# The opening of a decoder layer on 8 cores: G_all ahead of the second token block's squares, hT of two blocks by two engines, products and transposes interleaved, another order of DMAs

## The chip, the cores and the metric

The kernel runs on the 8 cores of one Trainium2 chip. Each core has a matrix engine (TensorE, PE in the profile), VectorE (DVE), ScalarE (ACT), GpSimd (POOL) and SyncE (SP), which only issues DMAs here, and 16 DMA engines that all queues share. The metric is the device time of the slowest core, in microseconds. Every core does the same program on its own data: one prompt sequence of 2048 tokens and 16 sample sequences of 4 tokens.

## The reference

A layer of a decoder is computed for a prompt group and a sample group, which share the weights.

```python
def layer(x, c, ...):
    shift, scale, gate = split(silu(c) @ w_ada + b_ada, 3)
    h = rmsnorm(x, g_pre) * (1.0 + scale) + shift
    conv_val, conv_glu, conv_gate, z, xbc, dt_raw, m_conv, m_ssm = split_cols(h @ w_in, IN_SIZES)
    u = conv_val * sigmoid(conv_glu)
    u, new_conf_buf = causal_dwconv(u, conf_buf, conf_dw_w, conf_dw_b)      # 31 taps
    u = silu(layernorm(u)) * silu(conv_gate)
    branch_conv = u @ w_conf_out
    ...                                       # Mamba-2 branch on z, xbc, dt_raw
    merged = sigmoid(m_conv) * branch_conv + sigmoid(m_ssm) * branch_ssm
    return x + gate * rmsnorm(merged @ w_o, g_post), new_conf_buf, new_ssm_buf, new_h
```

The change lies in the first three lines and in `u`: the modulation from `c`, the normalised and modulated tokens `h`, and the gated product of two projections.

## The kernel before, in words

**The opening.** The prompt has 16 tiles of 128 tokens, taken in four blocks of four tiles, and the 64 sample tokens are a block of their own. PE first multiplies silu(c) by eight pieces of w_ada, 1 MB each (`ada`, L445); ACT copies the rows out (`row`, L909), PE turns them (`turn`, L466), and DVE makes modT (shift and scale, L1244) and from it G_all = (1 + scale) g_pre (L1247). For each token block k, DVE squares and sums four tiles (`square`, L1146), POOL takes the power -1/2 (`rms`, L1537 and L1539), DVE scales the tiles to xn (`normal`, L1155), PE transposes them in four quarters of two 128-row pieces each (`pro`, L479), and ACT writes hT = G_all * xn^T + shift from PSUM (`pro`, L864, two activations to a quarter). The quarters use three PSUM banks in turn, so quarter r waits until quarter r-3 has been read out.

**The products.** `vg(n)` (L502) multiplies one token tile by the value and the gate columns of half the channels: 16 matmuls of 512 columns, two PSUM banks, which alternate between even and odd n. n = 0 to 16 are the first half of the channels (weights wv0), n = 17 to 33 the second (weights wv1). ACT takes the sigmoid (`glu`, L873), DVE multiplies (`glu`, L1190) into one of four buffers ust. SP writes that tile to DRAM (`write_u`, L1794, four DMAs in rows of 256 bytes), from where it is read back in another order for the convolution. `vg(n)` waits for the DVE product of tile n-2, and DVE's product of tile n waits until the DMAs of tile n-4 have landed, as both use one buffer.

**What sets the order.** Every engine runs a list written out by hand. PE: ada 0 to 7, turn, pro(0), and then for k = 0 to 3 pro(k+1) and the four products of block k. ACT has the same order. DVE: squares and scaling of block 0, of block 1, then modT, G_all, and the products with the squares and the scaling of later blocks between them. SP: small constants, w_ada 0 to 2, the tiles of block 0, w_ada 3 to 7, the tiles of blocks 1 and 2 (a tile of block 2 overwrites one of block 0 and waits for its scaling), the sample tokens, block 3 and the writes of ust. POOL issues the DMAs that convert float32 to bf16: wv0 when w_ada 6 has landed (L1543), then rms(0) to rms(3), and behind these wv1 (L1572) and the old convolution rows st_cs (DRAM to DRAM, L1574), and later the convolution's weights Tc (L1552). Each queue is worked off in its own order. After vg(16) come the projection of dt (L508, L511), the second half of the channels and the convolution, and all the rest of the layer.

Of the kernel before, what the change touches and what calls it, by code (L numbers as in the profile page):

```python
# [80 lines left out]
def build_pass(known):  # L81
# [222 lines left out]
    wada_in, x_in, w_in_, wo_in = ring("wada_in", 12), ring("x_in", 8), ring("w_in", 2), ring("wo_in", 2)  # L304
    ka_in, vg_in, gt_in, tc_in = tally("ka_in", 16), ring("vg_in", 2), ring("gt_in", 4), ring("tc_in", 2)
    ud_out, u4_in, cs_in, up_out = ring("ud_out", 4), ring("u4_in", 3), tally("cs_in", 16), ring("up_out", 2)
# [120 lines left out]
    def bcall(t, u, width):  # L427
        g, s = divmod(u, 4)
        return t[:, 4 * s:4 * s + 4, 4 * g:4 * g + 4].unsqueeze(3).broadcast_to([128, 4, 4, width])

    def chunk(u, c):
        a = 512 * (u % 4) + 128 * c
        return slice(a, a + 128)

    with nc.Block() as block:

        @block.tensor
        def _(e):
# [31 lines left out]
            def pro(k):  # L470
                if k < NB:
                    e.wait_ge(*dve_done["xn", k, 3])
                    for q in range(4):
                        r = 4 * k + q
                        if r >= 3:
                            e.wait_ge(*act_done["hT", r - 3])
                        for kc in (2 * q, 2 * q + 1):
                            for i in range(4):
                                ins = e.transpose(psb(4 + r % 3)[:, (kc % 2) * 512 + i * 128:(kc % 2) * 512 + i * 128 + 128],  # L479
                                                  xn[k % 2][:, i, kc * 128:(kc + 1) * 128], identb)  # L480
                        ins.then_inc(*pe_done.up("xt", k, q))
# [8 lines left out]
            def vg(n):  # L490
                h, i = tile(n)
                a, np_ = rows(i)
                if h == 0:
                    e.wait_ge(*(act_done["hT", i // 4 * 4 + 3] if i < 16 else dve_done["hTs"]))
                if n in (0, 17):
                    e.wait_ge(*vg_in[h].total())
                if n >= 2:
                    e.wait_ge(*dve_done["u", n - 2])
                w = wv[h].rearrange("p (j k c) -> p j k c", j=2, k=8)
                for j in range(2):  # L500
                    for kc in range(8):
                        ins = e.matmul(ps[2 * (n % 2) + j][0:np_, :], lhsT=hT[:, kc, a:a + np_], rhs=w[:, j, kc, :], start=(kc == 0), stop=(kc == 7))  # L502
                ins.then_inc(*pe_done.up("vg", n))
# [100 lines left out]
            pro(0)  # L604
            for k in range(4):
                pro(k + 1)
                for i in range(4 * k, 4 * k + 4):
                    vg(i)
            vg(16)
# [240 lines left out]
        def _(e):  # L850
# [5 lines left out]
            def pro(k):  # L856
# [3 lines left out]
                for q in range(4):  # L860
                    r = 4 * k + q
                    e.wait_ge(*pe_done["xt", k, q])
                    for kc in (2 * q, 2 * q + 1):
# [51 lines left out]
            pro(0)  # L915
            for k in range(4):
                pro(k + 1)
                for i in range(4 * k, 4 * k + 4):
                    glu(i)
            glu(16)  # L920
# [214 lines left out]
        def _(e):  # L1135
# [15 lines left out]
            def normal(k):  # L1151
                e.wait_ge(*pool_done["rs", k])
                e.wait_ge(*dve_done["ss", k])
                for i in range(4):
                    e.tensor_scalar(out=xn[k % 2][:, i, :], in0=xt[4 * (k % 2) + i], scalar1=ssx[:, 2, i:i + 1], scalar2=32.0, op0=ALU.mult,  # L1155
                                    op1=ALU.mult).then_inc(*dve_done.up("xn", k, i))

            def square_s():
                e.wait_ge(*xs_in_["x"])
# [78 lines left out]

            for k in range(2):
                for i in range(4):  # L1240
                    square(k, i)
                normal(k)
            e.wait_ge(*pe_done["turn", 0])
# [4 lines left out]
                                   in1=prm[:, PC_GPRE:PC_GPRE + 8].unsqueeze(2).broadcast_to([128, 8, 17]),  # L1248
                                   op0=ALU.add, op1=ALU.mult).then_inc(*dve_done.up("G_all"))
            for k in range(4):  # L1250
                for i in range(4):
                    glu(4 * k + i)
                    if k < 2 and i < 2:
                        square(k + 2, 2 * i)
                        square(k + 2, 2 * i + 1)
# [4 lines left out]
                    if k == 2 and i == 2:  # L1260
                        normal_s()
                    if k == 3 and i == 0:
                        hidden_s()
# [257 lines left out]
        def _(e):  # L1521
# [20 lines left out]
            for j in range(2):  # L1542
                e.dma_start(out=wv0[:, 4096 * j:4096 * j + 4096], in_=w_vg[0, :, 4096 * j:4096 * j + 4096]).then_inc(*vg_in[0].up(j))  # L1543

# [23 lines left out]

            for k in range(4):
                rms(k, 128)  # L1570
            for j in range(2):
                e.dma_start(out=wv1[:, 4096 * j:4096 * j + 4096], in_=w_vg[1, :, 4096 * j:4096 * j + 4096]).then_inc(*vg_in[1].up(j))  # L1572
            for h in range(2):
                e.dma_start(out=ud[h, :, :, 64:82, :].rearrange("c t b g -> (c t) (b g)"),  # L1574
                            in_=st_cs[h].rearrange("c t b g -> (c t) (b g)")).then_inc(*cs_in.up(h))
            rms(NB, 64)
            e.wait_ge(*pe_done["xt", 3, 3])
# [200 lines left out]
        def _(e):  # L1778
# [43 lines left out]
            for i in range(3, 8):  # L1822
                ada(i)
            for k in range(1, 3):
                for i in range(4):
# [249 lines left out]
```

## Time and profile before

| | us |
|---|---|
| median of 3 runs | 1512.85 (1510.84 to 1514.83) |
| the profiled execution | 1511.81 |
| its span on the slowest core (core 6) | 1509.7 |
| spans of the eight cores | 1497.0 to 1509.7 |
| PE busy | 1348.7 (89% of the span) |
| first product vg(0) begins | 75.71 |
| vg(16) ends, projection of dt begins | 159.92 |

The span runs from the first to the last instruction of a core; the profiled time has 2.1 us around it. All stretches below are microseconds from the span's start on core 6. PE's busy share counts its matmuls with modelled ends. The granted clock of PE is given as a share of 2.4 GHz, so 0.50 is 1.2 GHz. In the rows on DMA queues, q0 is the queue that POOL issues to and q1 the one of SP.

### The profile page before, as it was taken

What the parts mean: (1) busy time and instruction counts of PE and PEld (TensorE: products, weight loads), DVE (VectorE), ACT (ScalarE), POOL (GpSimd) and SP (SyncE); (2) the same over time, 40 slices, a digit from 0 to 9 for tenths busy, and PEclk for the clock granted to TensorE, in tenths of its full rate; (3) what the DMA queues carried; (4) which work ended last, traced back from release to release, by engine and by line L of the source; (5) the groups of instructions that cost most, each with busy time, mean ns of one, the idle gap of its engine ahead of it and who ended that gap; (6) DMA issues with size and microseconds to landing.
All of it is one profiled execution on the core that took longest, in us unless ns stands there. A gap on an engine that the chain in (4) does not pass through costs nothing.

```text
span 1509.7 us, 29156 instructions; the slowest of 8 cores (1497.0 to 1509.7 us)
## 1 busy us (share of the span) xinstructions
PE 1348.7 (89%) x8604; PEld 666.9 (44%) x8604; DVE 775.6 (51%) x1511; ACT 750.8 (50%) x1476; POOL 571.9 (38%) x605
## 2 busy tenths in 40 slices
PE   5486889885889999999999999999998999999997
PEld 2243444543544444444444444444443444444443
DVE  1251586867225756667575676857666112111133
ACT  1242552645646667667676767767665111111143
POOL 1010340500045555465564556556463001222255
PEclk9798999897899999999999999999999999999999
DMA  9929646232321524526153262513324823223146
GB/s 281 252 30 138 132 74 157 45 57 42 112 49 30 126 62 96 125 52 159 28 119 90 71 149 52 140 42 91 93 58 102 259 43 98 43 52 68 22 160 245
DMA packets 125519, 152.64 MB, mean 101 GB/s; under 512 B 29374, under 2 KB 105406, under 8 KB 121242
## 3 DMA queue, kind: packets, MB, share of 16 engines
q1 hardware_dynamic: 112410, 104.70, 23.1%
q0 software_dynamic: 12960, 46.08, 18.7%
q8 instruction: 78, 1.28, 0.4%
q14 instruction: 71, 0.58, 0.1%
HBM read 155.76 MB, written 43.95 MB: 132 GB/s over the span
## 4 chain that ended last, share of the span: by engine, by line
PE 68%; DVE 7%; DMA 6%; issue 6%; POOL 6%; ACT 5%; SPq 1%; DVEq 0%; ACTq 0%; POOLq 0%
PE ps L649 17%; PE ps L786 11%; PE ps L789 7%; PE ps L645 5%; PE ps L502 5%; PE ps L844 4%; PE ps L570 3%; DMA xt<-xp 3%; DMA ud<-ust 2%; PE ps L682 2%; POOL Dg L1615 1%; PE ps L752 1%; PE ps L457 1%; POOL yg L1745 1%; DVE bst L1219 1%
## 5 line engine op out<-in xcount | busy, mean ns | idle before, releaser
L649 PE MATMUL ps<-hT,rb 128*128 128x512 bf16 x1536 | 365.6, 381 | 26.1 <-ACT xact L978 15.9
L649 PEld LDWEIGHTS ps<-hT,rb 128*128 128x128 bf16 x1536 | 136.4, 98 | 215.1 <-issue 78.4
L1060 ACT ACTIVATE sgc<-ps 128x512 f32<-128x512 f32 (+1 forms) x80 | 40.8, 522 | 234.3 <-PE ps L789 231.3
L502 PE MATMUL ps<-wv,hT 128*128 128x512 bf16 (+1 forms) x544 | 126.3, 393 | 13.5 <-DVE ust L1190 13.5
L645 PE MATMUL ps<-xpad,Dg 128*128 128x512 bf16 x512 | 122.7, 382 | 6.1 <-POOL xpad L1623 4.5
L1634 POOL TENSOR_TENSOR Hd<-HT,dt_all 128x256 f32<-128x256 f32 x128 | 87.8, 686 | 100.9 <-DVE HT L1359 100.6
L1740 POOL TENSOR_TENSOR xdtd<-xdt,dt_all 128x1024 bf16<-128x1024 bf16 x32 | 60.9, 1902 | 169.9 <-DVE xdt L1484 169.9
L1355 DVE TENSOR_TENSOR ytmp<-ps,dt_all 128x256 f32<-128x256 f32 x128 | 54.0, 422 | 134.0 <-PE ps L699 132.4
L786 PE MATMUL ps<-yn,rc 128*128 128x512 bf16 x512 | 115.7, 379 | 0.0
L1347 DVE SCALAR_TENSOR_TENSOR MT<-ps,cbm 128x512 bf16<-128x512 f32 x128 | 87.7, 686 | 53.1 <-ACT ps L988 46.4
L973 ACT ACTIVATE xpad<-ps 128x512 bf16<-128x512 f32 x128 | 76.3, 596 | 62.0 <-PE ps L649 50.0
L1454 DVE TENSOR_TENSOR sgc<-ps,sgc 128x512 f32<-128x512 f32 (+1 forms) x40 | 23.2, 597 | 147.0 <-ACT sgc L1060 147.0
L978 ACT ACTIVATE xact<-ps,KF 128x512 bf16<-128x512 f32 x128 | 83.6, 687 | 18.0 <-PE ps L645 8.8
L1760 POOL TENSOR_TENSOR merged<-merged,sgc 128x512 bf16<-128x512 bf16 (+1 forms) x40 | 40.0, 1010 | 130.2 <-DVE sgc L1454 130.2
L502 PEld LDWEIGHTS ps<-wv,hT 128*128 128x128 bf16 (+1 forms) x544 | 54.2, 101 | 79.5 <-issue 23.3
L1745 POOL TENSOR_TENSOR yg<-yg,zs 128x1024 f32<-128x1024 f32 x32 | 68.0, 2125 | 31.3 <-DVE yg L1372 31.3
L988 ACT ACTIVATE ps<-ps 128x512 f32<-128x512 f32 x128 | 74.0, 579 | 11.4 <-PE ps L682 10.7
L983 ACT ACTIVATE zs<-ps 128x512 bf16<-128x512 f32 x64 | 38.2, 597 | 80.7 <-PE ps L649 78.8
L786 PEld LDWEIGHTS ps<-yn,rc 128*128 128x128 bf16 x512 | 49.7, 98 | 58.5
L1567 POOL COPY U<-U 128x656 bf16<-128x656 bf16 x32 | 43.3, 1377 | 78.3 <-PE ps L570 36.1
L645 PEld LDWEIGHTS ps<-xpad,Dg 128*128 128x128 bf16 x512 | 45.0, 97 | 62.9 <-issue 17.8
L1065 ACT ACT_TABLE_LOAD x55 | 70.6, 1283 | 1.0
(259 smaller groups left out, 2587.8 us busy)
## 6 DMA issues: line engine op xcount, KB each, us to landing
h0f<-st_h SPq DMA_DIRECT2D x64, 256.0 KB, 4.5
o_hs<-h0f SPq DMA_DIRECT2D x64, 256.0 KB, 2.8
wa<-w_ada SPq DMA_DIRECT2D x12, 1024.0 KB, 15.8
rb<-w_wg POOLq DMA_DIRECT2D x8, 1536.0 KB, 11.4
xt<-xp SPq DMA_DIRECT2D x16, 512.0 KB, 20.5
h0T<-st_hT POOLq DMA_DIRECT2D x32, 256.0 KB, 4.7
ynd<-ynst SPq DMA_DIRECT2D x32, 256.0 KB, 2.2
yn<-ynd SPq DMA_DIRECT2D x4, 2048.0 KB, 21.3
```

The lines of the kernel that those rows point to most:

```text
L502: ins = e.matmul(ps[2 * (n % 2) + j][0:np_, :], lhsT=hT[:, kc, a:a + np_], rhs=w[:, j, kc, :], start=(kc == 0), stop=(kc == 7))
L645: ins = e.matmul(bank, lhsT=Dg[:, j, tap, :], rhs=xpad[u % 2][:, j, tap:tap + 512], start=(tap == 0), stop=(tap == 3))
L649: ins = e.matmul(bank, lhsT=w[:, kc, c0_:c0_ + 128], rhs=hT[:, kc, blk(s)], start=(kc == 0), stop=(kc == 7))
L786: e.matmul(bank, lhsT=w[:, cc, :], rhs=rhs, start=(cc == 0), stop=(cc == nk - 1))
L789: ins = e.matmul(bank, lhsT=w[:, nk + kc, :], rhs=hT[:, kc, blk(k)], start=(kc == 0), stop=(kc == 7))
L973: e.activation(out=xpad[u % 2][:, j, 3:515], in_=bank, func=AF.Copy).then_inc(*act_done.up("ev", "p", u, j))
L978: e.activation(out=xact[u % 2][:, j, :], in_=bank, func=AF.Silu, bias=prm[:, col:col + 1]).then_inc(*act_done.up("ev", "c", u, j))
L988: e.activation(out=ps[5 + c % 2], in_=ps[5 + c % 2], func=AF.Exp).then_inc(*act_done.up("E", n))
L1065: e.activation(out=wrm[:, j:j + 1], in_=epsb, func=AF.Exp if j else AF.Silu).then_inc(*act_done.up("wrm", n, j))
L1347: e.scalar_tensor_tensor(out=MT[c % 2], in0=v3(ps[5 + c % 2], 4), scalar=1.0, in1=cbm[:, c:c + 1, :].broadcast_to([128, 4, 128]), op0=ALU. ...
L1634: e.tensor_tensor(out=hq(Hd), in0=hq(HT[u // 4 % 2]), in1=bch(cdv, u, c, 64), op=ALU.mult).then_inc(*pool_done.up("Hd", n))
L1745: e.tensor_tensor(out=yg[(n - 1) % 2], in0=yg[(n - 1) % 2], in1=zs[(n - 1) % 2], op=ALU.mult).then_inc(*pool_done.up("yg", n - 1))
```

## The change

G_all is computed as soon as block 0 is scaled, ahead of block 1's squares. hT of blocks 0 and 1 is written by two engines: quarters 0 and 2 by ACT, quarters 1 and 3 by DVE (new function `hidden`, named in `HT_DVE`). The transposes of the next block stand after the second of a block's four products and not ahead of the first, on PE and on ACT alike. The two halves of wv0 have semaphores of their own, and the second is waited for only where it is read. SP holds the tiles of block 1, and all behind them, until the first half of wv0 has landed. POOL issues wv1 behind rms(1) and st_cs behind rms(2), no longer behind rms(3).

```diff
@@ PE @@
-                            e.wait_ge(*act_done["hT", r - 3])
+                            e.wait_ge(*(dve_done if r - 3 in HT_DVE else act_done)["hT", r - 3])
...
-                    e.wait_ge(*(act_done["hT", i // 4 * 4 + 3] if i < 16 else dve_done["hTs"]))
-                if n in (0, 17):
-                    e.wait_ge(*vg_in[h].total())
+                    if i < 8:
+                        e.wait_ge(*act_done["hT", i // 4 * 4 + 2])
+                        e.wait_ge(*dve_done["hT", i // 4 * 4 + 3])
+                    else:
+                        e.wait_ge(*(act_done["hT", i // 4 * 4 + 3] if i < 16 else dve_done["hTs"]))
+                if n == 17:
+                    e.wait_ge(*vg_in.total())
...
+                    if n == 0:
+                        e.wait_ge(*vg0_in[j][0])
...
             for k in range(4):
+                vg(4 * k)
+                vg(4 * k + 1)
                 pro(k + 1)
-                for i in range(4 * k, 4 * k + 4):
-                    vg(i)
+                vg(4 * k + 2)
+                vg(4 * k + 3)
@@ ACT @@
+                    if r in HT_DVE:
+                        continue
...
@@ DVE @@
+            def hidden(k):
+                for q in (1, 3):
+                    r = 4 * k + q
+                    e.wait_ge(*pe_done["xt", k, q])
+                    for kc in (2 * q, 2 * q + 1):
+                        ins = e.tensor_scalar(out=hT[:, kc, blk(k)], in0=psb(4 + r % 3)[:, (kc % 2) * 512:(kc % 2) * 512 + 512],
+                                              scalar1=G_all[:, kc, 0:1], scalar2=modT[:, kc, 0:1], op0=ALU.mult, op1=ALU.add)
+                    ins.then_inc(*dve_done.up("hT", r))
...
-            for k in range(2):
-                for i in range(4):
-                    square(k, i)
-                normal(k)
+            for i in range(4):
+                square(0, i)
+            normal(0)
...
+            e.wait_ge(*dve_done["G_all"])
+            hidden(0)
+            for i in range(4):
+                square(1, i)
+            normal(1)
             for k in range(4):
                 for i in range(4):
                     glu(4 * k + i)
+                    if k == 0 and i == 1:
+                        hidden(1)
...
-                    if k == 3 and i == 0:
+                    if k == 3 and i == 1:
                         hidden_s()
@@ POOL @@
-            for k in range(4):
-                rms(k, 128)
+            rms(0, 128)
+            rms(1, 128)
+            e.wait_ge(*pe_done["ada", 7])
             for j in range(2):
-                e.dma_start(out=wv1[...], in_=w_vg[1, ...]).then_inc(*vg_in[1].up(j))
+                e.dma_start(out=wv1[...], in_=w_vg[1, ...]).then_inc(*vg_in.up(j))
+            rms(2, 128)
             for h in range(2):
                 e.dma_start(out=ud[h, :, :, 64:82, :]..., in_=st_cs[h]...).then_inc(*cs_in.up(h))
+            rms(3, 128)
             rms(NB, 64)
@@ SP @@
             for i in range(3, 8):
                 ada(i)
+            e.wait_ge(*vg0_in[0][0])
             for k in range(1, 3):
                 for i in range(4):
                     x(k, i)
```

How the instructions stand on DVE from the last scaling of block 0 on; xt_85 to xt_88 are the tiles of block 1, xn_101 is their scaled form. Before:

```order
L1155 TENSOR_SCALAR xn_100<-xt_74,ssx 128x1024
L1146 SCALAR_TENSOR_TENSOR xn_101,ssx<-xt_85 128x1024 [waits x_in4]
L1146 SCALAR_TENSOR_TENSOR xn_101,ssx<-xt_86 128x1024 [waits x_in5]
L1146 SCALAR_TENSOR_TENSOR xn_101,ssx<-xt_87 128x1024 [waits x_in6]
L1146 SCALAR_TENSOR_TENSOR xn_101,ssx<-xt_88 128x1024 [waits x_in7]
L1155 TENSOR_SCALAR xn_101<-xt_85,ssx 128x1024 [waits pool_done,dve_done]
L1155 TENSOR_SCALAR xn_101<-xt_86,ssx 128x1024
L1155 TENSOR_SCALAR xn_101<-xt_87,ssx 128x1024
L1155 TENSOR_SCALAR xn_101<-xt_88,ssx 128x1024
L1244 TENSOR_TENSOR modT<-ps,KF 128x272 [waits pe_done]
L1247 SCALAR_TENSOR_TENSOR G_all<-modT,KF 128x136 [waits dve_done]
```

The same place now:

```order
L1169 TENSOR_SCALAR xn_100<-xt_74,ssx 128x1024
L1266 TENSOR_TENSOR modT<-ps,KF 128x272 [waits pe_done]
L1269 SCALAR_TENSOR_TENSOR G_all<-modT,KF 128x136 [waits dve_done]
L1177 TENSOR_SCALAR hT<-ps,G_all,modT 128x512 [waits dve_done,pe_done]
L1177 TENSOR_SCALAR hT<-ps,G_all,modT 128x512
L1177 TENSOR_SCALAR hT<-ps,G_all,modT 128x512 [waits pe_done]
L1177 TENSOR_SCALAR hT<-ps,G_all,modT 128x512
L1160 SCALAR_TENSOR_TENSOR xn_101,ssx<-xt_85 128x1024 [waits x_in4]
```

The two instructions of modT and G_all and the four that write hT quarters 1 and 3 stand ahead of block 1's squares, which wait for its tiles.

On PE, from the transposes of block 1 to the first products (wv_107 is wv0). Before:

```order
L479 MATMUL ps<-KB,xn_101 128x128 [waits dve_done,act_done]
L479 MATMUL ps<-KB,xn_101 128x128 x7
L479 MATMUL ps<-KB,xn_101 128x128 [waits act_done]
L479 MATMUL ps<-KB,xn_101 128x128 x7
L479 MATMUL ps<-KB,xn_101 128x128 [waits act_done]
L479 MATMUL ps<-KB,xn_101 128x128 x7
L479 MATMUL ps<-KB,xn_101 128x128 [waits act_done]
L479 MATMUL ps<-KB,xn_101 128x128 x7
L502 MATMUL ps<-wv_107,hT 128x512 [waits act_done,vg_in0]
L502 MATMUL ps<-wv_107,hT 128x512 x15
```

Now:

```order
L510 MATMUL ps<-wv_107,hT 128x512 [waits act_done,dve_done,vg0_in0]
L510 MATMUL ps<-wv_107,hT 128x512 x7
L510 MATMUL ps<-wv_107,hT 128x512 [waits vg0_in1]
L510 MATMUL ps<-wv_107,hT 128x512 x7
L510 MATMUL ps<-wv_107,hT 128x512 [waits act_done,dve_done]
L510 MATMUL ps<-wv_107,hT 128x512 x15
L481 MATMUL ps<-KB,xn_101 128x128 [waits dve_done]
L481 MATMUL ps<-KB,xn_101 128x128 x7
L481 MATMUL ps<-KB,xn_101 128x128 [waits act_done]
```

Two products (32 matmuls) stand ahead of the transposes of block 1, and the first of them waits for each half of wv0 where it reads it.

On POOL, around the loads of wv1 (wv_89). Before:

```order
L1537 TENSOR_SCALAR ssx<-ssx 128x4 [waits dve_done]
L1539 TENSOR_TENSOR ssx<-ssx,mhalf 128x4 [waits pool_done]
L1572 DMA wv_89<-w_vg 128x4096 x2
L1574 DMA ud<-st_cs 128x2304 x2
L1537 TENSOR_SCALAR ssx<-ssx 64x1 [waits dve_done]
```

Now:

```order
L1602 DMA wv_89<-w_vg 128x4096 [waits pe_done]
L1602 DMA wv_89<-w_vg 128x4096
L1566 TENSOR_SCALAR ssx<-ssx 128x4 [waits dve_done]
L1568 TENSOR_TENSOR ssx<-ssx,mhalf 128x4 [waits pool_done]
L1605 DMA ud<-st_cs 128x2304 x2
L1566 TENSOR_SCALAR ssx<-ssx 128x4 [waits dve_done]
```

wv1 stands two rms ahead of its old place, st_cs one.

## Rows read from the trace of the kernel before

**Rows 1.** The page, part 2: granted PE clock in tenths, 40 slices of 37.7 us.

```profile
PEclk9798999897899999999999999999999999999999
```

**Rows 2.** Chain that ended last, 0 to 200: start, us, what.

```profile
20.79 40.38 DMA xt<-xp
...
75.91 5.06 PE ps L502 x16
...
114.52 29.02 DMA ud<-ust
...
159.92 3.30 PE ps L508 x128
```

**Rows 3.** Timeline, 38 to 76: start, us, engine line operation, [idle before <-releaser].

```profile
38.69 1.07 POOL L1543 DMA_DIRECT2D wv<-w_vg  x2 [32.11 <-DMA wa<-w_ada]
...
50.07 1.15 PE L466 MATMUL ps<-KF,modR 17*128 17x17 f32 x16 [0.83 <-ACT modR L909]
51.16 1.51 PE L479 MATMUL ps<-KB,xn 128*128 128x128 bf16 x24
...
61.26 1.23 DVE L1146 SCALAR_TENSOR_TENSOR xn<-xt 128x1024 bf16<-128x1024 f32 x1 [2.67 <-DMA xt<-xp]
...
64.31 2.74 DVE L1155 TENSOR_SCALAR xn<-xt,ssx 128x1024 bf16<-128x1024 f32 x4 [1.81 <-POOL ssx L1539]
...
66.97 0.43 DVE L1244 TENSOR_TENSOR modT<-ps,KF 128x272 f32<-128x272 f32 x1
67.95 10.82 ACT L864 ACTIVATE hT<-ps,modT,G_all 128x512 bf16<-128x512 bf16 x16 [18.02 <-DVE G_all L1247]
```

**Rows 4.** Timeline of PE and of DVE, 92 to 180.

```profile
93.70 1.50 PE L479 MATMUL ps<-KB,xn 128*128 128x128 bf16 x24 [2.39 <-DVE xn L1155]
...
96.44 13.98 PE L502 MATMUL ps<-wv,hT 128*128 128x512 bf16 x64
...
128.87 0.40 PE L486 MATMUL ps<-KB,xns 64*128 64x64 bf16 x8
...
143.62 0.69 DVE L1190 TENSOR_TENSOR ust<-sgl,ps 128x512 bf16<-128x512 f32 x1 [15.87 <-DMA ud<-ust]
...
144.46 1.86 PE L502 MATMUL ps<-wv,hT 128*128 128x512 bf16 x4 [11.62 <-DVE ust L1190]
...
175.84 0.69 DVE L1295 TENSOR_SCALAR dt_all<-ps 128x512 f32<-128x512 f32 x1 [0.55 <-ACT dts L939]
...
177.43 0.41 DVE L1301 CAST cpt<-dt_all 128x512 bf16<-128x512 f32 x1
```

**Rows 5.** DMA queues, 43 to 58: packets, MB, share of 16 engines.

```profile
q0 software_dynamic: 259, 1.99, 80.6%
q1 hardware_dynamic: 273, 0.99, 20.6%
```

**Rows 6.** DMA queues, 60 to 64.

```profile
q1 hardware_dynamic: 395, 1.44, 103.4%
```

**Rows 7.** DMA queues, 127 to 137.

```profile
q0 software_dynamic: 270, 1.11, 96.7%
q1 hardware_dynamic: 266, 0.06, 4.7%
```

**Rows 8.** DMA issues in 38 to 39.2, 109 to 109.9, 112.3 to 116: KB each, us to landing.

```profile
wv<-w_vg POOLq DMA_DIRECT2D x1, 1024.0 KB, 14.1
...
wv<-w_vg POOLq DMA_DIRECT2D x1, 1024.0 KB, 12.0
...
ud<-ust SPq DMA_DIRECT2D x4, 32.0 KB, 24.8
```

**Rows 9.** DMA queues, 84 to 112.

```profile
q1 hardware_dynamic: 3888, 0.89, 19.7%
```

**Rows 10.** Windows: PE busy (instructions), PE clock, DMA share, GB/s.

```profile
55.00:60.00 5.00, 0.00 (x0) 0.51 0.97 235
...
70.00:79.00 9.00, 7.69 (x46) 0.50 0.49 133
```

More of the change, by code:

```diff
@@ L304, in build_pass @@
     wada_in, x_in, w_in_, wo_in = ring("wada_in", 12), ring("x_in", 8), ring("w_in", 2), ring("wo_in", 2)
-    ka_in, vg_in, gt_in, tc_in = tally("ka_in", 16), ring("vg_in", 2), ring("gt_in", 4), ring("tc_in", 2)
+    ka_in, vg0_in, vg_in, gt_in, tc_in = tally("ka_in", 16), ring("vg0_in", 2), tally("vg_in", 16), ring("gt_in", 4), ring("tc_in", 2)
     ud_out, u4_in, cs_in, up_out = ring("ud_out", 4), ring("u4_in", 3), tally("cs_in", 16), ring("up_out", 2)
@@ L429, in bcall @@
         return t[:, 4 * s:4 * s + 4, 4 * g:4 * g + 4].unsqueeze(3).broadcast_to([128, 4, 4, width])
+    HT_DVE = (1, 3, 5, 7)
     def chunk(u, c):
@@ L916, in _ @@
             for k in range(4):
+                glu(4 * k)
+                glu(4 * k + 1)
                 pro(k + 1)
-                for i in range(4 * k, 4 * k + 4):
-                    glu(i)
+                glu(4 * k + 2)
+                glu(4 * k + 3)
             glu(16)
@@ L1542, in _ @@
             for j in range(2):
-                e.dma_start(out=wv0[:, 4096 * j:4096 * j + 4096], in_=w_vg[0, :, 4096 * j:4096 * j + 4096]).then_inc(*vg_in[0].up(j))
+                e.dma_start(out=wv0[:, 4096 * j:4096 * j + 4096], in_=w_vg[0, :, 4096 * j:4096 * j + 4096]).then_inc(*vg0_in[j].up(0))
             def fetch(kind, i):
@@ L1567, in line_up @@
                 e.tensor_copy(out=U5[z % 2][:, :, 1:83], in_=U4[:, :, a:a + 8].rearrange("p b g -> p g b")).then_inc(*pool_done.up("ul", z))
-            for k in range(4):
-                rms(k, 128)
+            rms(0, 128)
+            rms(1, 128)
+            e.wait_ge(*pe_done["ada", 7])
             for j in range(2):
-                e.dma_start(out=wv1[:, 4096 * j:4096 * j + 4096], in_=w_vg[1, :, 4096 * j:4096 * j + 4096]).then_inc(*vg_in[1].up(j))
+                e.dma_start(out=wv1[:, 4096 * j:4096 * j + 4096], in_=w_vg[1, :, 4096 * j:4096 * j + 4096]).then_inc(*vg_in.up(j))
+            rms(2, 128)
             for h in range(2):
```

## The prediction

> **What bounds the kernel now.** Read the clock first: all five slices under 9 lie among the first eleven [rows 1], and the clock falls after pauses, so PE starves near the layer's opening. Then the chain of waits, from its start [rows 2]. For 40.38 us it is the loading of x, in fact two waits of DVE for block 1's tiles one behind the other; the first product begins only at 75.91. The second foreign piece is 29.02 us of a DMA ud<-ust; behind it PE works through to 159.92, where the 17 products of the first half end. So two things set the stage's end: the start of the products, and a gap of 11.62 us up to 144.46, where DVE waited 15.87 us for the buffer of tile 7 to be written out [rows 4]. Last the timeline [rows 3]: the modulation was turned by 51.2 and block 0 transposed by 52.7, yet modT began at 66.97, because DVE had squares and scaling of block 1 ahead of it, and their last tile came at 61.26. ACT waited 18.02 us for G_all. From 163 on the chain goes over PE, ACT and DVE, with no load that comes by an absolute time, so I count what the opening gains as gained at the end.
>
> **G_all earlier, hT by two engines.** modT can start at 51.35 instead of 66.97. From modT's start to the first ACT write is 0.98 us [rows 3], so ACT begins hT at 52.3. Of its 16 activations each took 10.82/16 = 0.68 us, a quarter 1.35. ACT does quarters 0 and 2 (to 55.0). DVE's form, a tensor_scalar from bf16 in PSUM, is not in the trace. Bounds: 0.41 (a 512-column cast from SBUF) to 0.69 (a 512-column tensor_scalar from float32 in PSUM) [rows 4]; I take 0.65, as the second is the nearer row, so a quarter 1.3. Quarter 3 is transposed after quarter 0 has left its bank (53.7, plus 0.8), and DVE ends it at 55.9; with 0.41 it would be 55.4. vg(0) can start at 56.0 instead of 75.7, if wv0 is there.
>
> **wv0 and block 1.** Per DMA engine a half of wv0 is 8 packets of 8 KB, a tile of x is 8 of 4 KB, xst 4, st_cs 16 of 4.6 KB, a tile of ud 32 of 256 bytes (rows of each DMA over 16 engines). In 43 to 58 both queues had work and served 259 against 273 packets: one for one [rows 5]. A wv packet cost 0.806*240/259 = 0.75 us, an x packet beside it 0.18, together 0.93. Alone an x packet cost 1.034*64/395 = 0.17 [rows 6]. The first half of wv0 landed 14.1 us after its issue [rows 8], of which 8*0.93 = 7.4 are packets and 6.7 start and end. Without x beside it: 38.7 + 6.7 + 8*0.75 = 51.4. SP then issues block 1, whose first packets I put at 53. Three of wv0's 16 packets are still to come; they and three of x take 2.8 us, the other 29 of block 1 4.9, and with 1.5 us to the semaphore the last tile lands at 62.2. Before it was 61.3 [rows 3]: held back for 10 us it comes 1 us later, since the same bytes go in another order. wv0's second half lands at 57, ahead of its reader at 59. Bounds of the hold: 0 (nothing idle) to 4 us (if SP's restart costs as much as POOL's start).
>
> **At nothing.** The split wait on wv0 hides behind vg(0)'s first eight matmuls; waited for in full it would cost the 1.3 us from 56.0 to wv0's landing. The sample block's hT, now behind product 13 on DVE, has its transposes by 131.5 and its first reader at 138. SP's added wait delays no write, as the first product comes 16 us later.
>
> **Two products ahead of pro(1).** vg(0) and vg(1) run from 56.0 to about 64. The clock was down to half in 55 to 60 and was still 0.50 in 70 to 79 [rows 10], where the first product took 5.06 us [rows 2] against 13.98/4 = 3.5 of a dense one [rows 4]; a restart after a pause costs 1.6, the first of two levels, 1.2 GHz, for its first half. Squares, rms and scaling from the last tile's landing to the last xn took 67.05 - 61.26 = 5.8 [rows 3]: xn(1) is ready at 68.1. Then pro(1), with ACT on alternate quarters: 3.4; vg(2) and vg(3) from 71.5 with one restart to 80.1, vg(4) and vg(5) to 87.0, pro(2) 2.7 [rows 4] to 89.7. hidden(1) on DVE (2.6 us) ends near 74.5, squares of block 2 near 77, with no one late.
>
> **What is late next: the buffers of ust.** DVE's product 4 waits for ud(0), and vg(6) for product 4. SP has ud(0) behind x(3,*) in its queue. x(2,*) and xst are through at 66.7. wv1 is issued when rms(1) is done, 65.1, and its packets start some 4.3 us later (of the 6.7), 69.4: ahead of before by 44 us, and in the middle of block 3's load. x(3,*) begins at 68 and has sent 8 packets of 32 by then. Now one for one: 16 wv1 packets and 16 of x take 16*0.93, to 84.3. st_cs is issued after rms(2), at 78.3, and is in line by 82.6, so q0 has no gap: 8 of st_cs at 0.967*160/270 = 0.57 [rows 7] with the last 8 of x at 0.18, to 90.3; the other 8 of st_cs with 8 of ud(0), at 0.57 and 0.03, to 95.1; then ud(0) is alone at 0.197*448/3888 = 0.023 us a packet [rows 9], 95.7, and 2.3 to land: 98. Product 4 is done at 98.7, vg(6) starts at 98.8 and not at 89.7. That wait of 9 us is new; still, vg(6) comes 4.5 us ahead of its old time (96.44 + 7.0).
>
> **The rest of the stage.** vg(6) with a restart to 103.9, vg(7) to vg(9) to 114.4, pro(3) 2.7, vg(10) to vg(13) to 131.1, pro(4) 0.4 [rows 4], vg(14) to vg(16) to 142.0. The old gap of 11.6 with its restart is gone, as wv1 and st_cs are through by 96; only the 16 packets of Tc stand beside the writes, near 120, and a tile's 32 packets get through them in 10 us, within the 14 that four buffers give. Before, the stage ended at 159.92: 17.9 us earlier. From both sides: 29 if ud(0) is not held, 11 if each unknown goes wrong. Profiled execution 1511.81 - 17.9 = 1493.9; it lay 1.04 under the median of the runs shown, so 1495.
>
> **A rule weighed.** In rows 7 the small ud packets went one for one with q0's (266 against 270), and tile 7's writes took 24.8 us to land [rows 8], which is that pace. The Trainium skill (DMA: Bandwidth & Descriptors, Queues, rings and completion order) says that each engine takes the queues in turn but drains a whole packet of some 9 to 17 descriptors before it switches. Were each ud row a descriptor of such a packet, ud(0) would pass in two to four turns and be in time, which is rival A; the trace's rows speak for one row at a time.
>
> **Rivals.**
> A, the writes are not held. ud(0) lands by 89.7. For it: ud writes cost almost nothing by themselves [rows 9]; and if st_cs comes some us later than I put it, q0 has a hole. Against: rows 7 and 8. Then vg(6) to vg(9) run 89.7 to 103.5, pro(3) to 106.2, the rest to 131: 29 us, 1484.
> B, the loads are slower than reckoned. SP's restart costs 4 us and not 1.5, so rms(1), wv1 and st_cs are 2.4 later; SP can't issue ud(0) until its full queue has drained, 2 to 3 more; packets in this stretch cost a tenth more, 2. Product 4 comes at 105: gain 11, 1502. For it: wv1's first half took 12.0 to land though hardly anything stood beside it [rows 8].
> C, slower. One mechanism: the writes of ust starve behind q0. ud(0) gets its first turn at 90.3; if it then needed the 29.02 us that tile 7 needed [rows 2], product 4 would come at 119.3 and the stage end 3.4 us later than before, 1516. It decides from a landing at 98 + 17.9 = 116. Against: tile 7 had wv1, st_cs and Tc, 48 packets an engine, beside it, while here 8 are left.
> D, the gain is given back before the end, because something later goes by the clock on the wall: 1512.85. Against: the chain has no such link.
>
> **How the numbers follow.** My forecast 0.60 (1490 to 1499), A 0.22, B 0.13, C 0.03, D 0.02. The time is 1495. The range reaches to A's and B's times with a us or two: 1483 to 1503. What a measurement of this kernel tells from no change is 0.3%, 4.5 us. Faster 0.60 + 0.22 + 0.13 = 0.95, same 0.02, slower 0.03.
>
> **What would show it.** First product at 56, G_all at 52; first half of wv0 landing 51 to 52; last tile of block 1 at 62; a wait of DVE L1213 on DMA ud<-ust at product 4, with PE idle some 9 us until about 99; no such wait at product 11; dt's projection at 142. The forecast is wrong if PE has no gap ahead of vg(6) (A), if the last tile of block 1 lands after 65 (B), or if the distance from dt's projection to the end is over 3 us off the 1349.8 of before.

## The result, and the profile after

The changed kernel takes 1498.43 us, the median of 4 runs (1497.21 to 1499.34), against 1513.84 for the kernel before; the ratio is 0.991 with a 95% interval of 0.9898 to 0.9922, that is 12 to 15 us faster. The forecast was 1495, with a range of 1483 to 1503. Ratios here and below compare undisturbed runs only; some medians hold a disturbed run, so the ratio is the figure to go by.

The page of the slowest core, which is now core 4: span, granted clock in tenths, and DMA share of the slices of 37.4 us.

```profile
span 1496.0 us, 29026 instructions; the slowest of 8 cores (1484.2 to 1496.0 us)
...
PEclk9979999996899999999999999999999999999999
DMA  9975446403122615336151452613334823233147
```

The slowest core was 6 before. Single cores moved by between 1.0 us (core 4) and 25.5 us (core 6), as each core's later stages take more or less time from one execution to the next. So I read means over the eight cores: spans of 1504.8 before and 1490.9 after, 13.9 less; the projection of dt began at 159.8 and now at 145.8, 14.0 less. All of the gain is made in the opening and none of it is lost later.

The chain that ended last in the changed kernel, 0 to 200: start, us, what. It answers to [rows 2].

```profile
11.42 27.72 DMA wa<-w_ada
39.67 10.57 DMA wv<-w_vg
51.73 12.52 DMA xt<-xp
64.34 1.25 DVE xn L1160 x2
...
72.42 30.72 DMA ud<-ust
103.23 0.70 DVE ust L1213
104.06 1.86 PE ps L510 x4
...
148.43 3.30 PE ps L516 x128
```

The 29.02 us of a write that ended at 143.62 have become 30.72 us of another write that ends at 103.23. The long piece is not gone; it is tile 0's write instead of tile 7's, 40 us earlier.

The timeline of DVE and of PE, to be held against [rows 3, 4].

```profile
51.90 0.44 DVE L1266 TENSOR_TENSOR modT<-ps,KF 128x272 f32<-128x272 f32 x1 [6.76 <-PE ps L468]
52.92 1.00 DVE L1177 TENSOR_SCALAR hT<-ps,G_all,modT 128x512 bf16<-128x512 bf16 x2 [0.18 <-PE ps L481]
...
64.34 1.23 DVE L1160 SCALAR_TENSOR_TENSOR xn<-xt 128x1024 bf16<-128x1024 f32 x1 [0.24 <-DMA xt<-xp]
...
103.23 0.69 DVE L1213 TENSOR_TENSOR ust<-sgl,ps 128x512 bf16<-128x512 f32 x1 [19.85 <-DMA ud<-ust]
```

```profile
56.66 7.14 PE L510 MATMUL ps<-wv,hT 128*128 128x512 bf16 x31 [1.57 <-DVE hT L1177]
70.38 3.72 PE L481 MATMUL ps<-KB,xn 128*128 128x128 bf16 x32 [6.58 <-DVE xn L1169]
...
90.98 0.61 PE L481 MATMUL ps<-KB,xn 128*128 128x128 bf16 x8 [0.89 <-ACT hT L876]
104.06 1.86 PE L510 MATMUL ps<-wv,hT 128*128 128x512 bf16 x4 [12.47 <-DVE ust L1213]
```

modT is made at 51.90 instead of 66.97 and the first product runs at 56.66 instead of 75.7. Then PE waits 6.58 us for block 1, and 12.47 us ahead of vg(6) because DVE's product 4 waits for the write of tile 0. vg(6) began at 103.3 before, on core 6, and begins at 104.06 now, on core 4: of the 19 us by which the first product is earlier nothing is left at this point. Over the eight cores it begins at 99.7 to 104.1 now, on the mean less than a us earlier than before. What the stage gains comes behind it, where the wait at product 11 is missing.

Windows of PE on core 4: busy, weight loads, other engines, then clock, DMA share, GB/s.

```profile
56.00:64.00 8.00, 7.01 (x31) 2.99 (x32) 3.80 (x6) 1.98 (x3) 0.00 (x0) 1.00 0.97 312
91.00:104.00 13.00, 0.59 (x8) 0.42 (x8) 0.77 (x2) 3.86 (x6) 0.00 (x0) 0.57 0.89 166
```

The granted clock is 1.00 (2.4 GHz) where PE starts its products, behind a pause of 1.57 us, and 0.57 on the mean of the stretch with the new gap of 12.47 us.

### The profile page after: what moved, and what is told of

It reads as the page before. It is cut to its first block, busy times and chain, and to the rows that moved or that the text cites. A ratio compares the mean times of both kernels' runs of the same rounds, so it can differ in the third digit from the quotient of the medians.

```text
span 1496.0 us, 29026 instructions; the slowest of 8 cores (1484.2 to 1496.0 us)
## 1 busy us (share of the span) xinstructions
PE 1328.2 (89%) x8462; PEld 665.8 (45%) x8604; DVE 779.3 (52%) x1519; ACT 745.4 (50%) x1468; POOL 567.5 (38%) x605
## 4 chain that ended last, share of the span: by engine, by line
PE 67%; DMA 7%; DVE 7%; issue 6%; POOL 6%; ACT 4%; SPq 1%; DVEq 0%; ACTq 0%; POOLq 0%
PE ps L659 17%; PE ps L796 11%; PE ps L799 7%; PE ps L510 6%; PE ps L655 5%; PE ps L854 4%; DMA wa<-w_ada 2%; DMA ud<-ust 2%; PE ps L578 2%; PE ps L692 1%; POOL Dg L1647 1%; DVE ynst L1413 1%; PE ps L459 1%; PE ps L762 1%; POOL yg L1777 1%
## 5 line engine op out<-in xcount | busy, mean ns | idle before, releaser
L659 PE MATMUL ps<-hT,rb 128*128 128x512 bf16 x1488 | 357.6, 381 | 32.8 <-ACT xact L992 14.0
L655 PE MATMUL ps<-xpad,Dg 128*128 128x512 bf16 x480 | 115.7, 381 | 10.2 <-POOL xpad L1655 4.5
L987 ACT ACTIVATE xpad<-ps 128x512 bf16<-128x512 f32 x128 | 76.3, 596 | 62.2 <-PE ps L659 47.2
L1596 POOL COPY U<-U 128x656 bf16<-128x656 bf16 x32 | 42.5, 1351 | 75.4 <-DMA U<-ud 49.7
```

Source lines behind the costliest of these rows:

```text
L655: ins = e.matmul(bank, lhsT=Dg[:, j, tap, :], rhs=xpad[u % 2][:, j, tap:tap + 512], start=(tap == 0), stop=(tap == 3))
L659: ins = e.matmul(bank, lhsT=w[:, kc, c0_:c0_ + 128], rhs=hT[:, kc, blk(s)], start=(kc == 0), stop=(kc == 7))
L987: e.activation(out=xpad[u % 2][:, j, 3:515], in_=bank, func=AF.Copy).then_inc(*act_done.up("ev", "p", u, j))
```

## Which part brought the gain: e1 and e2

**e1** is the kernel before with the order on GpSimd's queue alone.

```diff
-            for k in range(4):
-                rms(k, 128)
+            rms(0, 128)
+            rms(1, 128)
+            e.wait_ge(*pe_done["ada", 7])
             ...                                   # the two DMAs of wv1
+            rms(2, 128)
             ...                                   # the two DMAs of st_cs
+            rms(3, 128)
```

> The kernel before with one part of the change: on GpSimd's queue wv1 stands behind rms(1) and st_cs behind rms(2); G_all, hT, the products and SP are as before. My theory (the gain is the removed wait at tile 7's buffer, and all that the earlier first product brings is eaten by the wait of product 4 for ud(0), which ends with the loads at 98 to 104 whatever starts first): no wait of about 16 us at product 11, but one of 0 to 4 us at product 4, dt's projection at 146 to 148 instead of 159.9, and 13 us off the kernel, 1500. Rival (G_all and the interleaving bring the gain): under 4 us off, 1509 or more.

Measured: ratio 0.9907 (0.9891 to 0.9922), median 1497.13, the projection of dt at 146.3 on the mean of the cores. PE's timeline in e1 on its slowest core:

```profile
76.05 15.58 PE L502 MATMUL ps<-wv,hT 128*128 128x512 bf16 x64
94.03 1.50 PE L479 MATMUL ps<-KB,xn 128*128 128x128 bf16 x24 [2.40 <-DVE xn L1155]
...
129.54 17.56 PE L502 MATMUL ps<-wv,hT 128*128 128x512 bf16 x80
```

The first product is as late as before, no product waits for a write, and products 12 to 16 run in one piece. Moving wv1 and st_cs by themselves gives the whole gain of the change. The wait at product 4 that the expectation had at 0 to 4 us is not there.

**e2** is the changed kernel with G_all late.

```diff
+            for i in range(4):
+                square(1, i)
+            normal(1)
             e.wait_ge(*pe_done["turn", 0])
             ...                                   # modT, G_all, hidden(0)
-            for i in range(4):
-                square(1, i)
-            normal(1)
```

> The changed kernel with G_all put back behind the scaling of block 1; all else as changed. My theory: the first product begins at about 75 instead of 56.7, PE then has no gap ahead of vg(6), which starts at 103 to 105 as in the changed kernel, and the time is the changed kernel's within 2 us, 1498 to 1500. Rival (the early start is worth its 19 us minus the wait of 12.5): 6 us or more slower, 1504 or more.

Measured: ratio 0.9892 (0.9874 to 0.991), median 1496.56; dt's projection at 143.6. It is no slower than the changed kernel, and the two intervals overlap. On core 0:

```profile
73.47 9.48 PE L510 MATMUL ps<-wv,hT 128*128 128x512 bf16 x32 [1.36 <-DVE hT L1177]
82.79 1.50 PE L481 MATMUL ps<-KB,xn 128*128 128x128 bf16 x24
...
102.28 13.97 PE L510 MATMUL ps<-wv,hT 128*128 128x512 bf16 x64
```

The products begin 18 us later and PE has no long pause ahead of vg(6), which begins at 102.28. In the changed kernel the same 18 us are two waits. So G_all ahead, hT by two engines and the interleaving are worth nothing together in the changed kernel (e1 has none of them, and its ratio is 0.9907 against 0.991); a wait behind them takes what they give.

My theory had that wait ending at the same time whatever starts first, and this the traces do not bear out. In the packets of the traces the last row of tile 0's write is served at 96.4 to 100.5 in the changed kernel, at 85.3 to 88.6 in e1 and at 86.7 to 91.1 in e2. What differs is the issue of st_cs. It stands behind rms(2), rms(2) behind the squares of block 2, and these stand between the first products, so early products bring st_cs forward. POOL issues it at 76.2 to 79.5 in the changed kernel and at 88.0 to 92.6 in e1 and e2; here core 4 of the changed kernel and core 0 of e2:

```profile
79.32 1.39 POOL L1605 DMA_DIRECT2D ud<-st_cs  x2
```

```profile
90.86 1.74 POOL L1605 DMA_DIRECT2D ud<-st_cs  x2
```

In e2 wv1 is through by then and st_cs is not there yet, so that block 3 and tile 0's write have the engines nearly to themselves. In 86 to 92 on core 0 q0 has no packet at all:

```profile
q1 hardware_dynamic: 1480, 0.93, 56.0%
```

In the changed kernel st_cs follows wv1 without such a hole. The early start itself sets off the load that it then waits behind. This is read from the traces; a changed kernel with st_cs alone put later was not run.

## Why tile 0's write takes 30 us: e3 and e4

The two DMA queues on core 4 of the changed kernel, in 72 to 86 (wv1 beside block 3) and 90 to 97 (st_cs beside block 3): packets, MB, share.

```profile
q0 software_dynamic: 223, 1.70, 79.1%
q1 hardware_dynamic: 222, 0.84, 21.0%
```

```profile
q0 software_dynamic: 140, 0.57, 68.4%
q1 hardware_dynamic: 137, 0.50, 32.1%
```

As in [rows 5, 7] both queues get as many rows as each other, whatever the rows' length. The 137 packets of q1 in the second window have 0.50 MB, 3.6 KB each: they are block 3's rows, and not those of tile 0's write, which have 256 bytes. That write stands behind block 3 in SP's queue. Its 512 rows are served from 99.2 to 100.4 on core 4 (in 1.2 to 2.6 us on each core), when the loads are nearly through. The window 99 to 101:

```profile
q1 hardware_dynamic: 1098, 0.43, 80.3%
q0 software_dynamic: 30, 0.09, 21.7%
```

So most of the 30 us is block 3's tiles taking turns with wv1 and st_cs, and only the end is the write. If turns by row are the rule here, smaller rows on q0 must let SP's queue through.

**e3** loads wv1 and st_cs in quarter rows.

```diff
-            for j in range(2):
-                e.dma_start(out=wv1[:, 4096 * j:4096 * j + 4096], in_=w_vg[1, :, 4096 * j:4096 * j + 4096])...
+            for j in range(8):
+                e.dma_start(out=wv1[:, 1024 * j:1024 * j + 1024], in_=w_vg[1, :, 1024 * j:1024 * j + 1024])...
             for h in range(2):
+                for j in range(4):
+                    c = slice(576 * j, 576 * j + 576)          # of the 2304 columns of st_cs[h]
```

> The changed kernel with wv1 and st_cs loaded in DMAs of a quarter of the row each (2 KB and 1.15 KB written per row instead of 8 and 4.6 KB), 8 DMAs each instead of 2: the same bytes. Theory of turns by row (a queue with small rows gets one row for each row of the other queue): ud(0)'s rows wait a quarter as long for each turn, so ud(0) lands at 86 to 92 instead of 103, and PE's gap ahead of vg(6) shrinks from 12.5 to under 4 us: 1488 to 1492. Rival one (the bytes have to go through first, whatever the rows): ud(0) at 100 to 104, 1498. Rival two (a queue drains several rows in a turn): ud(0) moves by under 3 us either way.

Measured: ratio 0.9869 (0.9854 to 0.9884), median 1492.28; dt's projection at 138.4. In 72 to 90 on core 4:

```profile
q0 software_dynamic: 878, 1.61, 62.8%
q1 hardware_dynamic: 863, 2.17, 40.6%
```

Still one for one, 878 to 863, but a q0 row costs 0.628 * 288 / 878 = 0.21 us instead of 0.791 * 224 / 223 = 0.79, and q1 moves more bytes than q0. Product 4 comes at 90.2 to 96.5 instead of 98.8 to 103.2, and PE's gap is 3.3 to 5.2 us instead of 10.6 to 13.3. Block 3's last row is served by 87.2 on core 4 instead of 101.9. Tile 0's rows now do stand beside q0's, on core 4 from 86.2 to 94.1; in 86 to 94:

```profile
q0 software_dynamic: 608, 1.08, 92.5%
q1 hardware_dynamic: 601, 0.22, 16.1%
```

Product 5 now waits a little behind product 4 too, and on some cores product 6 (core 4 here):

```profile
96.54 0.69 DVE L1213 TENSOR_TENSOR ust<-sgl,ps 128x512 bf16<-128x512 f32 x1 [10.91 <-DMA ud<-ust]
101.48 0.69 DVE L1213 TENSOR_TENSOR ust<-sgl,ps 128x512 bf16<-128x512 f32 x1 [1.97 <-DMA ud<-ust]
```

The rival that only bytes count is refuted. The one that a queue drains several rows in a turn had tile 0 moving by under 3 us, and it moved by some 7; whether both queues might take long turns of equal length is weighed further down. The forecast of 86 to 92 for the landing was too early on five of the eight cores, and the time is at the upper end of the 1488 to 1492; how that divides between the loads' speed and the turns I did not settle.

**e4** has eight buffers ust for the first 17 tiles; the other four lie in a part of v that is free until the gates write it.

```diff
+    def ub(n):
+        return n % 8 if n < 17 else n % 4
```

> The changed kernel with eight buffers ust instead of four for the first 17 tiles, so that product 4 waits for no write. My theory: PE's gap ahead of vg(6) goes, and next the scaling of block 3 waits for its last tile at 92 to 97, which pro(3) meets late by 0 to 3 us; dt's projection at 134 to 138 instead of 142.7 to 148.4 and 10 us off the changed kernel, 1488. Rival (something else late at 100, such as the tile of block 3 or st_cs): under 4 us off, 1494 or more.

Measured: ratio 0.9855 (0.9833 to 0.9877), which is 1489.3 against the 1511.23 of before beside it; dt's projection at 138.9, 7 us earlier, not 10. By the ratios it is 8 us off the changed kernel. No product waits for a write. The next wait is for block 3's last tiles, as expected, but longer, 4.4 to 6.6 us of PE and not 0 to 3, and at another place: their squares stand on DVE ahead of product 6, so it is vg(8) that waits, before pro(3) is reached. On core 0:

```profile
101.86 1.23 DVE L1168 SCALAR_TENSOR_TENSOR xn<-xt 128x1024 bf16<-128x1024 f32 x1 [3.07 <-DMA xt<-xp]
```

```profile
103.84 6.48 PE L518 MATMUL ps<-wv,hT 128*128 128x512 bf16 x17 [5.67 <-DVE ust L1221]
```

Block 3's last tiles land at 97 to 103, in turns with the rows of wv1 and st_cs; DVE stands at them with product 6 behind, and PE with it.

## Both loads late again, in small rows: e5 to e8, e11

**e5** has small rows, and both loads behind rms(3) as before the change, with four buffers.

```diff
-            rms(0, 128)
-            rms(1, 128)
-            e.wait_ge(*pe_done["ada", 7])
+            for k in range(4):
+                rms(k, 128)
             ...                                   # wv1 and st_cs as in e3, one behind the other
```

> The changed kernel with wv1 and st_cs in DMAs of a quarter of the row each and both behind rms(3) again, where they were before the change; four buffers ust. Theory of turns by row: block 3's tiles land by 78 and ud(0) in time, as nothing of q0 is beside them; later each ud tile's 32 rows take 32 turns of some 0.2 us, 7 us, under the 13.8 us that four buffers give, so no product waits for a write. PE has only the gap ahead of pro(1), dt's projection comes at 131 to 135 and the kernel takes 1482 to 1487, 12 to 16 us under the changed one. Rival (the bytes beside the writes count, not the turns): the old wait of some 15 us at product 11 is back and the time is 1496 or more.

Measured: ratio 0.9855 (0.9837 to 0.9873), median 1491.52; dt's projection at 138.3. The gap ahead of vg(6) is gone and no wait of 15 us is back, but three products wait some 6 us each (core 5):

```profile
119.09 0.69 DVE L1213 TENSOR_TENSOR ust<-sgl,ps 128x512 bf16<-128x512 f32 x1 [5.90 <-DMA ud<-ust]
126.33 0.69 DVE L1213 TENSOR_TENSOR ust<-sgl,ps 128x512 bf16<-128x512 f32 x1 [6.56 <-DMA ud<-ust]
133.10 0.69 DVE L1213 TENSOR_TENSOR ust<-sgl,ps 128x512 bf16<-128x512 f32 x1 [6.08 <-DMA ud<-ust]
```

They come 7 us apart, which is the time of one tile's write beside the loads. My sum had compared one tile's 7 us with the 13.8 us of four buffers. That is the test for a single write; for a stream of them the 7 us stand against PE's 3.5 us a tile, and the queue grows. The expectation was 5 to 9 us too low; e9 tests this reason below.

**e6 and e7** undo one part each in e5: e6 puts G_all late (the edit of e2), e7 puts pro(k+1) ahead of the four products again on PE and ACT, and hidden(1) ahead of product 0 on DVE.

> The kernel of e5 with G_all put back behind the scaling of block 1. Here no write holds the products, so the early start should be worth its price: first product at 73 to 75 instead of 55, two products more behind pro(1), 8 to 11 us slower than e5: 1492 to 1496. Rival (G_all early is worth nothing anywhere, as e2 showed it in the changed kernel): within 2 us of e5.

> The kernel of e5 with the interleaving undone: pro(k+1) ahead of the four products of block k on PE and ACT, hidden(1) ahead of product 0 on DVE; G_all stays early and hT of two blocks by two engines. The first product then waits for block 1's scaling in spite of the early G_all: it starts at 71 to 74, and the time is that of e6 within 2 us, 7 to 10 us over e5. Rival (PE's order doesn't matter, G_all does): within 2 us of e5.

Measured: e6 0.9952 (0.9935 to 0.997), median 1506.12, 14.6 us over e5; e7 0.9949 (0.993 to 0.9968), median 1504.70, 13.2 over e5. The first product begins at 73.7 and 72.1 on the mean, against 55.5, and dt's projection at 151.9 and 149.7 against 138.3. Where block 3 and tile 0's write pass without q0 beside them, either part undone costs most of the early start, more than the 7 to 11 us I had expected. With all parts of the opening undone (e11 below, also small rows behind rms(3)) the ratio is 0.9978, so either part by itself leaves some 4 us of the 18 or 19 that e5 has over e11. G_all early is of little use without two products ahead of pro(1), and they without it.

**e8** is e5 without SP's wait for wv0 ahead of block 1's tiles.

> The kernel of e5 without SP's wait for the first half of wv0 ahead of block 1's tiles. Block 1's last tile lands at 60 to 61.5 instead of 61 to 64.3, wv0's second half at 60 instead of 57, where vg(0) reads it from about 59: the one gains 1 to 3 us, the other costs 1. Within 2 us of e5 either way. Rival (the hold is what lets the first product start): 4 us or more slower.

Measured: ratio 0.9852 (0.9834 to 0.987), median 1490.80, within a us of e5; dt's projection at 136.5, 1.8 earlier. On seven cores PE waits 2.9 to 4.8 us for wv0's second half and no longer 5 to 6.5 for block 1. The hold moves a wait and makes it a little longer; in the time no difference shows.

**e11** is the kernel before with nothing but the small rows.

> The kernel before with nothing changed but the size of the rows of wv1 and st_cs, in DMAs of a quarter row; all still behind rms(3). Theory of turns: tile 7's write no longer takes 29 us; the one wait of 15.9 us at product 11 becomes a few waits of up to 6 us, as in e5, and dt's projection comes at 152 to 155 instead of 159.8: 5 to 8 us off, 1505 to 1508. Rival (the bytes count, not the turns): within 2 us of before.

Measured: ratio 0.9978 (0.9967 to 0.9988), median 1507.62, so 2 to 5 us off by the interval, under the 5 to 8 expected; dt's projection at 153.2 on the mean, 6.7 earlier. The wait of 15.87 us [rows 4] is three smaller ones (core 1):

```profile
134.84 0.69 DVE L1190 TENSOR_TENSOR ust<-sgl,ps 128x512 bf16<-128x512 f32 x1 [5.37 <-DMA ud<-ust]
141.67 0.69 DVE L1190 TENSOR_TENSOR ust<-sgl,ps 128x512 bf16<-128x512 f32 x1 [4.75 <-DMA ud<-ust]
148.89 0.69 DVE L1190 TENSOR_TENSOR ust<-sgl,ps 128x512 bf16<-128x512 f32 x1 [6.53 <-DMA ud<-ust]
```

About 2 us of what the stage gained here did not reach the end: the mean span is 4.8 us shorter. In the trace PE waits on six of the eight cores 2.6 to 4.0 us behind the projection of dt for dtl, a result of DVE; the kernel before has no such wait over 2 us. What holds DVE there I did not trace.

## Versions that beat both kernels: e9, e10 and e12

**e9** is e5 with the eight buffers of e4, **e10** is e3 with them (small rows, loads early as in the change).

> The kernel of e5 with eight buffers ust for the first 17 tiles. In e5 products 11 to 13 still waited 6 us each. My theory of it: while wv1 and st_cs are loaded (some 25 us), a tile's 32 rows take about 7 us, and PE makes a tile every 3.5, so the writes fall behind by 3 to 4 tiles, which four buffers can't hold and eight can. Then no product waits, dt's projection comes at 131 to 134 on the mean of the cores instead of 138.3, and the time is 1483 to 1487. Rival (what e5 lacks is lost to the loads themselves, not to the buffers): within 2 us of e5.

> The changed kernel (wv1 behind rms(1), st_cs behind rms(2)) with both in DMAs of a quarter row, and eight buffers ust for the first 17 tiles. In e4 (full rows, eight buffers) PE waited 5.5 us for product 6, behind block 3's tiles, which landed at 97 to 102 as they took turns with wv1's 8 KB rows. With 2 KB rows they take the same number of turns at a quarter: landed by 80 to 85, no gap there, dt's projection at 132 to 135 on the mean instead of 138.9, 1484 to 1488. Rival (the bytes go first in any case): within 2 us of e4, 1489 to 1491.

Measured: e9 0.9858 (0.984 to 0.9877), median 1489.47, no better than e5 by the ratio, although dt's projection comes at 129.4, 8.9 us earlier. The backlog was held by the buffers as I thought, no product among the first 17 waits for a write, and then it came back one wait further on (core 1):

```profile
154.89 0.68 DVE L1220 TENSOR_TENSOR usp<-sgl,ps 64x512 f32<-64x512 f32 x1 [11.40 <-DMA o_us<-usp]
```

```profile
156.31 5.85 PE L518 MATMUL ps<-wv,hT 128*128 128x512 bf16 x16 [12.40 <-DVE ust L1221]
```

The sample tile's output o_us stands behind the writes in SP's queue and behind st_cs, and product 17 waits for the buffer usp, which o_us reads. From dt's projection to the end e9 takes 1351.8 us on the mean, against 1345.0 before. Here the projection of dt was earlier and the end was not: the stage mark alone would have told a gain that isn't there.

e10 has 0.9826 (0.9809 to 0.9844), median 1484.12; dt's projection at 130.2, and the mean span from there on is 1346.1, as before the change (1345.0). In 72 to 86 on its slowest core, core 3, the small rows let block 3 through:

```profile
q0 software_dynamic: 634, 1.16, 59.3%
q1 hardware_dynamic: 641, 1.93, 42.5%
```

**e12** is e10 without SP's wait for wv0.

```diff
             for i in range(3, 8):
                 ada(i)
-            e.wait_ge(*vg0_in[0][0])
```

> The kernel of e10 without SP's wait for wv0's first half ahead of block 1's tiles. PE's only gap left in e10 is the one ahead of pro(1), behind block 1's tiles: their last landed at 60.6 to 64.2 there. Without the hold it lands at 60 to 61.5 (e8), and wv0's second half at 60 instead of 57. If the gap ahead of pro(1) decides, 1 to 2 us faster than e10, 1482 to 1484; if the hold matters for the start, 2 us or more slower, 1486.

Measured: ratio 0.9792 (0.9772 to 0.9812), median 1479.89, the fastest of all: 31 us off the kernel before, some 18 off the changed one. That is 4 us under e10 by the medians, more than the 1 to 2 us expected, but the two intervals just overlap and in e8 the same edit showed nothing in the time. dt's projection comes at 128.0 instead of 130.2, as it came 1.8 earlier in e8.

| kernel | ratio to before | first product | projection of dt | mean span |
|---|---|---|---|---|
| before | 1 | 75.4 | 159.8 | 1504.8 |
| changed | 0.991 | 55.6 | 145.8 | 1490.9 |
| e1, loads early alone | 0.9907 | 75.4 | 146.3 | 1491.6 |
| e2, G_all late | 0.9892 | 73.5 | 143.6 | 1489.8 |
| e3, small rows | 0.9869 | 55.2 | 138.4 | 1483.7 |
| e4, eight buffers | 0.9855 | 55.6 | 138.9 | 1481.6 |
| e5, small and late | 0.9855 | 55.5 | 138.3 | 1484.6 |
| e6, e5 with G_all late | 0.9952 | 73.7 | 151.9 | 1497.2 |
| e7, e5 not interleaved | 0.9949 | 72.1 | 149.7 | 1498.0 |
| e8, e5 without the hold | 0.9852 | 55.1 | 136.5 | 1481.3 |
| e11, before with small rows | 0.9978 | 74.9 | 153.2 | 1500.0 |
| e9, e5 with eight buffers | 0.9858 | 55.0 | 129.4 | 1481.2 |
| e10, e3 with eight buffers | 0.9826 | 54.5 | 130.2 | 1476.3 |
| e12, e10 without the hold | 0.9792 | 54.7 | 128.0 | 1472.5 |

The columns in microseconds are means over the eight cores of each kernel's profiled execution.

## Why the prediction was right, and where it was off

**The start.** modT at 51.35, ACT's hT at 52.3, the first product at 56.0: measured 51.90, 52.89 and 56.66 on core 4, and 55.6 as the mean for the product. A quarter of hT on DVE was put at 1.3 us and took 1.0, nearer the lower bound. The first half of wv0 was put at 51.4 and landed at 50.24 on core 4, where the chain shows 10.57 us from 39.67.

**Block 1's tiles.** The last was put at 62.2 and landed at 64.3 on core 4 and 61.2 on core 6. The order of the bytes was right; on the slower cores everything was 1 to 2 us late from there on.

**The wait that comes next.** That product 4 would wait for tile 0's write and PE with it was the main step, and it is there on all eight cores. Its size was put too small: 98 for the landing, against a product 4 that starts at 98.8 to 103.2, 101.2 as the mean, and a gap of 9 us against 10.6 to 13.3. Of the sum behind it three terms were off on core 4.
- The start: wv1 was issued at 67.2 instead of 65.1, but its first row was served 1.8 us behind the issue and not 4.3, at 69.0 where the sum had 69.4. So the later issue explains nothing.
- The order: block 3 was to have sent 8 of its 32 packets on each engine by then. SP issued it at 68.21 and all of it was served behind wv1's first row, on every core. So it stands beside all 32 rows of q0 and not 24, and ud(0) has next to no turns beside st_cs. At the prices of the sum, 16 * 0.93 + 16 * 0.75 = 26.9 us from 69.4, that costs about a us.
- The price of a turn, the largest: from wv1's first row to st_cs's last, at 101.8, the 32 turns took 32.8 us, 1.02 each, where the sum had 0.93 and 0.75. Only a part of this is in the windows (14 * 16 / 223 = 1.00 us in 72 to 86, 7 * 16 / 140 = 0.80 in 90 to 97); the rest I can't place.

**The sum.** 17.9 us were forecast and 14.0 measured as the mean at dt's projection, 13.9 in the spans. The step that was mis-sized is the term for tile 0's landing. All its numbers came from core 6, and core 6 came out nearly as forecast, 142.7 against 142.0, but in part by luck: there wv1's first row was served at 66.0, 3.4 us earlier than in the sum, and the 32 turns took 31.4 us, 0.98 each, so that two errors cancel. The other cores were up to 5.7 us later, and the kernel's time is that of the slowest. B had this mechanism, slower loads, with 11 us; the truth lies between it and my case.

**Given back later.** The forecast that the chain has no link to the clock on the wall held for the changed kernel. It did not hold for every one of these: in e9 the same backlog met product 17.

**What it didn't say.** The sum had vg(6) 4.5 us ahead of its old time and the rest from the missing gap at product 11. It stopped one question short: what the four parts are worth one by one. e1 and e2 give the answer, all to the loads' new place and nothing to the rest. It did put the issue of st_cs at 78.3 (79.3 on core 4) and said under A that a later st_cs would leave q0 a hole; it did not ask whether the early products are what brings st_cs so early. The traces of e1 and e2 have that hole.

**The rule weighed.** Rival A hung on whole packets being drained in a turn, as the Trainium skill has it (DMA: Bandwidth & Descriptors, Queues, rings and completion order). Here the counts were equal: 223 to 222, 140 to 137, and 878 to 863 when q0's rows were a quarter as long. Equal counts alone would also fit long turns of equal length on both queues. The start of wv1 speaks against that: its first row was served at 69.0 on core 4, and 9 rows in one turn, the low end of what the Trainium skill gives as typical on that page, would by an estimate at 0.79 us a row have kept q1's rows away for some 7 us. In 71 to 76 they were not away:

```profile
q0 software_dynamic: 73, 0.60, 81.0%
q1 hardware_dynamic: 56, 0.23, 16.3%
```

For the rows as the profile counts them the measurement decides against turns of that length. The changed kernel itself says nothing on turns of the 256-byte rows, as tile 0's had few of q0's beside them; [rows 7] and e3 do.

## What to carry to other kernels

Here a queue of small rows beside a queue of large ones got one small row for each large one, so tiles of 4 KB rows and writes of 256-byte rows waited for many times their own bytes, and a write also waited for the tiles ahead of it in its own queue. Give bulk loads rows no longer than needed, and place them where no buffer's release hangs on the other queue. When an early start brings nothing, look for the wait further on that has taken it and for what the early start sets off earlier itself (here the issue of st_cs), and test the parts of a change one at a time and again after that wait is gone: G_all early was worth nothing here and 14.6 us there. For a stream of writes compare the time of one with the time between two, not with the depth of the ring.

## What the runs showed of the hardware

In every window where both DMA queues had work they were served about as many rows as each other: 8 KB beside 4 KB (223 to 222), 4.6 KB beside 4 KB (140 to 137), 4.6 KB beside 256 bytes (270 to 266, [rows 7]), quarter rows beside 256 bytes (608 to 601). By the packets of these windows a row of 8 KB written from 16 KB of float32 cost 0.79 us of an engine and one of 2 KB 0.21, so here a quarter of the length cost about a quarter of the time (changed kernel and e3). The eight cores ran the same program and yet product 4, which waits for tile 0's write, started up to 4.4 us apart (98.8 to 103.2).
